# Attention in a decoder layer: two tiles in the first denominator step, the output's high part on ScalarE, the first modulation product later

## The diff under test

The first step of a chunk no longer copies the probability tile into `den`; the second step writes `den` as the sum of the first two tiles. Only where the second tile is narrower (chunks with qc of 0) the first 128 columns of each head are still copied. ScalarE's wait before it overwrites a tile counts accordingly. The cast of the divided output to `o_hi` goes from VectorE to ScalarE, behind the exponential 9 steps after the chunk's last (`HIGH`), and VectorE's subtraction to `o_lo` follows its addition of that step; the division stays where it was. The first pair's modulation product goes from step 25 to step 37.

```diff
         LAG = 4
+        HIGH = LAG + 5
         den_after = {min(last_of[c] + LAG, NS - 1): c for c in range(NC - 1)}
-        mod_after = {pair * PER + 25: pair for pair in range(PAIRS)}
+        mod_after = {pair * PER + (25 if pair else 37): pair for pair in range(PAIRS)}
...
                     act.wait_ge(pv_done, FROM + last_of[c] + 1)
                     if c >= 2:
-                        act.wait_ge(oh_ready, FROM + c - 1)
                         act.wait_ge(ol_ready, FROM + c - 1)
                     nc.scalar.activation(o_raw[:, c % 2], ops[c % 2][:, :], ACT.Copy).then_inc(o_out, 1)
 
-                evicted = 0
+                def high_part(c):
+                    act.wait_ge(o_ready, FROM + c + 1)
+                    nc.scalar.activation(o_hi[:, c // QC, c % QC * CH:(c % QC + 1) * CH], o_raw[:, c % 2], ACT.Copy).then_inc(oh_ready, 1)
+
+                high_after = {last_of[c] + HIGH: c for c in range(NC - 1)}
...
-                            act.wait_ge(den_step, FROM + n - NPROB + 1)
+                            act.wait_ge(den_step, FROM + n - NPROB + (2 if steps[n - NPROB][2] == 0 else 1))
                         nc.scalar.activation(prob[n % NPROB][:, :, w0:CH], ring[r % NRING][:, :, w0:CH], ACT.Exp).then_inc(exp_done, 1)
                         if n >= 2 and n - 2 == last_of[chunk_of[n - 2]]:
                             evict(chunk_of[n - 2])
+                        if n in high_after:
+                            high_part(high_after[n])
...
+                high_part(NC - 1)
...
                     nc.vector.tensor_tensor(o_raw[:, c % 2], o_raw[:, c % 2], inv[:, :], ALU.mult).then_inc(o_ready, 1)
-                    dve.wait_ge(o_ready, FROM + c + 1)
+
+                def low_part(c):
+                    pair, qc = c // QC, c % QC
                     oh, ol = o_hi[:, pair, qc * CH:(qc + 1) * CH], o_lo[:, pair, qc * CH:(qc + 1) * CH]
-                    nc.vector.tensor_copy(oh, o_raw[:, c % 2]).then_inc(oh_ready, 1)
                     dve.wait_ge(oh_ready, FROM + c + 1)
                     nc.vector.tensor_tensor(ol, o_raw[:, c % 2], oh, ALU.subtract).then_inc(ol_ready, 1)
 
                 divide_after = {last_of[c] + LAG + 2: c for c in range(NC - 1)}
+                low_after = {last_of[c] + HIGH: c for c in range(NC - 1)}
...
-                        nc.vector.tensor_copy(d, pr).then_inc(den_step, 1)
+                        if qc == 0:
+                            nc.vector.tensor_copy(den[c % 2][:, :, 0:P], prob[i % NPROB][:, :, 0:P]).then_inc(den_step, 1)
+                    elif j == 1:
+                        pr0 = prob[(i - 1) % NPROB][:, :, w0:CH]
+                        nc.vector.tensor_tensor(d, pr0, pr, ALU.add).then_inc(den_step, 1 if qc == 0 else 2)
                     else:
                         dve.wait_ge(den_step, FROM + i)
                         nc.vector.tensor_tensor(d, d, pr, ALU.add).then_inc(den_step, 1)
                     if i in divide_after:
                         divide(divide_after[i])
+                    if i in low_after:
+                        low_part(low_after[i])
...
                 divide(NC - 1)
+                low_part(NC - 1)
```

## What the kernel has to compute

```python
D_MODEL = 1024; SEQ = 2048; HEAD_DIM = 64; FOX_HEADS = 16; Q_BLOCK = 128

def fox_mixer(u, w_in, b_f, q_gain, k_gain, w_out):
    ...
    log_f = jax.nn.log_sigmoid((f + b_f).astype(jnp.float32))
    cum = jnp.cumsum(log_f, axis=1).transpose(0, 2, 1)
    kpos = jnp.arange(S)
    def block(i, qi, ci):
        s = jnp.einsum('bhqd,bhkd->bhqk', qi, k).astype(jnp.float32) * scale
        s = s + ci[..., None] - cum[:, :, None, :]
        qpos = i * Q_BLOCK + jnp.arange(Q_BLOCK)
        p, _ = masked_softmax(s, kpos[None, :] <= qpos[:, None])
        return jnp.einsum('bhqk,bhkd->bhqd', p.astype(v.dtype), v)
    ...
    return from_heads(o) @ w_out

# in the layer; mod also feeds the parts behind the attention
mod = cond @ ada_w[i] + ada_b[i]
h = h + g1 * y
u = rms_norm(h, norm_gain[i, 1]) * (1.0 + sc2) + sh2
h = h + g2 * moe_ffn(u, ...)
```

## Where the time went without the edit

| what | us |
|---|---|
| time, median of 3 (lowest to highest) | 2304.07 (2301.48 to 2305.29) |
| the profiled execution's own time | 2307.24 |
| its span | 2305.4 |
| attention, 677 to 1280 us of the span: TensorE busy | 572.98 of 603.00 |
| the same stretch: VectorE busy | 558.70 |
| the same stretch: ScalarE busy | 306.77 |
| the same stretch: GpSimd busy | 223.19 |
| `den` additions on VectorE, L1042, 288 of them | 363.3 |
| `den` copies on VectorE, L1039, 32 | 23.5 |
| casts to `o_hi` on VectorE, L1026, 32 | 18.5 |
| reciprocals on VectorE, L1020, 32 | 107.0 |
| exponentials on ScalarE, L1004, 320 | 273.1 |

### Its profile

How to read it: one execution, slowest core, us unless ns; L and a number is a source line. 1 busy time by engine, 2 the same in 40 slices (tenths; PEclk the granted TensorE clock), 3 DMA queues, 4 the chain that set the end, 5 groups by cost and what they waited for, 6 DMA issues and landing times. The chain is left out here.

```text
span 2305.4 us, 33503 instructions
## 1 busy us (share of the span) xinstructions
PE 2079.6 (90%) x10371; PEld 982.2 (43%) x10372; DVE 1288.2 (56%) x1186; ACT 801.8 (35%) x958; POOL 427.7 (19%) x351
## 2 busy tenths in 40 slices
PE   6599999989978999999999799927999999999992
PEld 3344544544433333333333355513545445444541
DVE  3744344330019999999999543474444444466650
ACT  2532232221124555455555222232323223353530
POOL 2602000000006144412452000021121211111110
PEclk8699999999999999999999899958999999999996
DMA  8213122141134343144421232336464756588755
GB/s 293 87 52 87 55 74 71 57 147 47 50 97 133 90 112 85 54 94 103 112 65 46 75 127 110 122 124 219 121 206 124 243 164 182 150 275 281 231 154 173
DMA packets 133934, 293.29 MB, mean 127 GB/s; under 512 B 10520, under 2 KB 43296, under 8 KB 133600
## 3 DMA queue, kind: packets, MB, share of 16 engines
q1 hardware_dynamic: 115424, 240.49, 32.1%
q0 software_dynamic: 12048, 43.26, 8.2%
q10 hardware_dynamic: 6384, 8.52, 1.0%
HBM read 228.54 MB, written 72.09 MB: 130 GB/s over the span
## 5 line engine op out<-in xcount | busy, mean ns | idle before, releaser
L1042 DVE TENSOR_TENSOR den<-den,prob 128x1024 f32<-128x1024 f32 (+3 forms) x288 | 363.3, 1261 | 31.1 <-ACT prob L1004 4.5
L1004 ACT ACTIVATE prob<-ring 128x1024 f32<-128x1024 f32 (+1 forms) x320 | 273.1, 894 | 239.6 <-PE ring L937 182.3
L951 PE MATMUL ops<-prob,v 128*64 128x512 f32 (+3 forms) x1280 | 271.6, 545 | 3.2 <-DMA v<-s_v 1.8
L1635 ACT ACTIVATE act_g<-gps 128x512 f32<-128x512 f32 x40 | 23.9, 597 | 422.2 <-PE gps L1584 422.2
L1553 POOL DMA_INDIRECT s_sum<-ys,idx_to x39 | 62.6, 1604 | 532.8 <-DVE ys L1690 247.9
L892 POOL TENSOR_TENSOR ada_sum<-ada_rows,cond 128x512 f32<-128x512 f32 x8 | 11.7, 1458 | 760.2 <-DMA ada_rows<-in_ada_w_dram 481.5
L609 DVE TENSOR_REDUCE hss<-sq 128x8 f32<-128x512 f32 x64 | 43.9, 685 | 169.5 <-ACT sq L473 169.5
L951 PEld LDWEIGHTS ops<-prob,v 128*64 128x64 f32 x1280 | 77.8, 136 | 135.4 <-issue 88.5
L933 PE MATMUL ring<-t_lo,t_hi 128*128 128x512 f16 (+3 forms) x320 | 114.0, 359 | 10.6 <-PEq L87 10.5
L1039 DVE COPY den<-prob 128x1024 f32<-128x1024 f32 x32 | 23.5, 736 | 178.1 <-ACT prob L1004 175.9
L522 PE MATMUL acc<-w_hi,u_hi 128*128 128x512 f16 x512 | 122.8, 383 | 0.0
(11 more groups left out here) (293 smaller groups left out, 3710.3 us busy)
## 6 DMA issues: line engine op xcount, KB each, us to landing
gate_stage<-in_moe_w_gate_dram SPq DMA_DIRECT2D x16, 2048.0 KB, 9.4
up_stage<-in_moe_w_up_dram SPq DMA_DIRECT2D x16, 2048.0 KB, 14.3
down_stage<-in_moe_w_down_dram SPq DMA_DIRECT2D x16, 2048.0 KB, 7.7
xt<-in_x_dram SPq DMA_DIRECT2D x32, 512.0 KB, 4.4
ada_rows<-in_ada_w_dram SPq DMA_DIRECT2D x64, 256.0 KB, 2.8
w_stage<-in_fox_w_in_dram SPq DMA_DIRECT2D x10, 1024.0 KB, 7.1
s_v<-vt ACTq DMA_DIRECT2D x32, 256.0 KB, 2.0
v<-s_v SPq DMA_DIRECT2D x8, 1024.0 KB, 11.7
```

The costliest lines, as they stand in the source:

```text
L951: mm = nc.tensor.matmul(ops[c % 2][rows, w0:CH], v[sl][:, j, rows], prob[i % NPROB][:, a, w0:CH], start=(j == 0), stop=(i == last_of[c]), ...
L1004: nc.scalar.activation(prob[n % NPROB][:, :, w0:CH], ring[r % NRING][:, :, w0:CH], ACT.Exp).then_inc(exp_done, 1)
L1042: nc.vector.tensor_tensor(d, d, pr, ALU.add).then_inc(den_step, 1)
```

## On the chip

The kernel now needs 0.71% less time.

The changed kernel took 2287.23 us, median of 4 runs (2284.99 to 2287.92), against 2303.07 us (2301.48 to 2305.29, 4 runs) before: ratio 0.9929, 95% interval 0.9912 to 0.9946, about 16 us faster. The profiled execution fell from a span of 2305.4 to 2286.1 us.

A forecast was written before the change was run, and what follows sets the result against it. TensorE was taken to bound the attention stage, VectorE nearly as full. Gains of 7.6 + 8 + 2 + 3 = 20.6 us, against about 1 us of stalls, gave 2304 - 20 = 2284 us, 8 times in 10 between 2275 and 2296.

The forecast's parts named there:

- What bounds the stage: Attention stage, middle stretch: TensorE bounds it, busy 72.32 of 75 us, with VectorE nearly as full at 70.90 us.
- The single wait for GpSimd's first sum, 7.6 us, goes entirely: First pair's modulation product, moved 12 steps later: TensorE's 7.6 us wait ends, since 12 steps are over 20 us.
- The new stalls where ScalarE waits for the division: ScalarE's cast in the attention stage: short new stalls, costing about 1 us.
- the way by which the prediction saw the kernel becoming slower: ScalarE waits for the multiplied output between two exponentials, delaying the next: time near 2315 us; chance of slower 0.05.
- The last additions: TensorE's 3.1 us wait for the last additions: 2 us of it counted as gained.
- The clock: Stretch of the long wait, clock 0.87, 5.2 us lost in 40: 3 us counted back with idle time gone.
- the short waits: TensorE's seven denominator-product waits for VectorE to empty the modulation's buffer, 12.2 us: 8 us counted as gained.

## Afterwards

### Why the prediction was right in its time and wrong in several of its terms

The prediction was 2284 us (2275 to 2296), 20 us below the kernel before; measured were 2287.23 us, 16 us below it, and 20.4 us less in the attention stage, by one trace of each.

**What bounds the stage, and that relief of VectorE pays only through TensorE's idle time: right.** VectorE's busy time in the stage fell from 560.7 to 519.7 us, 41 us (35 were counted from one copy of 0.69 and one cast of 0.43 us; all 32 of each took 23.5 and 18.5 us), and the stage by 20.4 us, which is what TensorE's waits (15.0 us) and the clock (5.5 us) gave up.

**The main cause of the 16 us** is that VectorE reaches the modulation's buffer in time in pairs 1 to 7. In each of them TensorE stood 0.9 to 2.3 us ahead of the denominator product, since VectorE was still adding tiles ahead of emptying that buffer. With the two-tile first step alone these waits went from 12.2 us to nothing, and the kernel took 2284.64 us (ratio 0.9907, 0.9891 to 0.9924): by the ratio all of the gain (0.9929 with all three parts), by the stage 18.6 of 20.4 us. The prediction had this term, but mis-sized: it counted 8 of the 12.2 us. The copy's own 0.8 us is not the whole relief: copies also go at the earlier chunks of the pair, and the additions ahead of the buffer no longer start beside GpSimd's next sum (1.23 us each; before, two of three took 1.88). That GpSimd is the cause of the slower ones is read from timelines, not tested.

**"The single wait for GpSimd's first sum, 7.6 us, goes entirely": this step failed.** It looked at whether the sum is ready 12 steps later, which it is, and not at who empties the product's buffer there. With the later product alone the kernel took 2308.90 us (ratio 1.0019, 1.0010 to 1.0029): TensorE waited 7.9 us for that buffer, because five more additions stood ahead on VectorE when the product was made, and the clock fell again, to 0.74 over 20 us. The later product can pay only where VectorE has been relieved. With the two tiles and the cast left on VectorE TensorE still waited 5.9 us for the buffer, and the stage was 1.9 us shorter than with the product at step 25. In the whole change the buffer's wait is 1.2 us, but GpSimd's second sum moves too, VectorE's additions slow down ahead of pair 1's step 12, and TensorE waits 4.1 us there. With the first product put back at step 25 in the whole change, TensorE waited 8.1 us for GpSimd again and at most 0.9 us for an exponential; the stage was 5.6 us longer, and the ratio, 0.9928 against 0.9929, shows no difference.

**The new stalls where ScalarE waits for the division, about 1 us: mis-sized.** TensorE's waits for exponentials rose from 1.4 to 7.7 us, 6.3 us, of which 4.1 us in one place. With the cast to `o_hi` and the subtraction to `o_lo` both two steps later the stage was 5.4 us shorter (2282.37 us, ratio 0.9904, against 0.9929 for the change as it is; the intervals, 0.9888 to 0.9921 and 0.9912 to 0.9946, overlap). ScalarE's wait for the multiplied output fell from 30.1 to 4.1 us there and TensorE's for exponentials to 1.1 us. So the way by which the prediction saw the kernel becoming slower was there in every pair from 1 on, in a mild form. (The prediction priced it at 2315 us; that is 1 us for each of 31 chunks, and at the twice that it also names the sum would be 2346 us.) In the change as it is ScalarE waited 30.1 us in 16 places, up to 6.0 us, and most of it was covered by work that TensorE had queued.

**The last additions, 2 us counted: 2.6 us came,** from 3.1 to 0.5 us. **The clock, 3 us counted: 5.5 us came.** The prediction saw only the stretch behind the long wait (0.87). Two later stretches, at 0.95 and 0.98, were at full clock once the short waits were gone. Each begins within 2 us behind a short wait for the modulation's buffer: half clock (1.2 GHz) from 959.4 to 966.2 us behind a wait of 2.18 us that ended at 958.2, and from 1181.2 to 1184.6 us behind one of 2.33 us that ended at 1179.7. With the later product alone the short waits stayed, and there the clock was at half from 887.6 to 891.0 us, at the end of one of 2.17 us that ended at 887.7. Other waits of 2.18 and 2.35 us had no such stretch behind them, and none of the six kernels without the short waits has one from 790 to 1250 us. So the short waits go with these falls of the clock, but a wait of this length does not always bring one.

So the sum came out near the measured time partly by luck, as errors offset each other: the short waits gave 4.2 us more than was counted, the clock 2.5 and the last additions 0.6 us, 7.3 us in all; against that the new waits for exponentials and for the product's buffer took 6.3 + 1.2 = 7.5 us where 1 us was counted. Of the three parts the two that take work from VectorE replace each other. With the cast on ScalarE, two steps later than in the change, the later product, and all copies left on VectorE, the kernel took 2283.50 us (ratio 0.9908, 0.9889 to 0.9927), no slower than with the two tiles.

### What to carry to other kernels

A wait on one engine's result moves rather than goes when the instruction is put later but its buffer is emptied by an engine that runs behind: ask of every moved product who frees its buffer, and how long that engine's queue is there. When two engines are both nearly full, taking a little work from the follower ahead of a shared buffer pays up to the wait it causes and no further; a second relief of the same queue added little here. Work handed to an engine with room still stands in its order: put it behind the point where its input is surely there, or the next instruction of the critical kind waits with it. Then look at what waits for its output: here the later cast kept the output's tile longer, and ScalarE's wait moved to the next output (17.7 us, 1.1 us of it felt by TensorE).

The Trainium skill, Perfetto Trace Analysis, section Optimizing Scalar/DVE Operations, says that handing work to ScalarE may make sense where VectorE is saturated. Here that held for the engine's load and not for the time: with the two tiles and the later product in, the cast's move to ScalarE changed the stage by 0.1 us (588.03 to 588.14 us) where it was put, and by 5.3 us for the better with the cast and the subtraction two steps later.

### What was not expected of the hardware

VectorE's additions of two SBUF tiles of 1024 columns took 1.23 us alone and 1.88 to 2.1 us each when they started with GpSimd's products and sums at work, and a cast went from 0.43 to as much as 1.38 us; GpSimd's own multiplications of 512 columns took 1.04 us in some places and 2.02 us in others. An addition that started just ahead of GpSimd's instruction kept its 1.23 us (878.68 against 878.97 us before, 875.46 against 875.52 us with the two tiles alone). So an engine's lateness fed itself: late additions met GpSimd's sum and became later.
